# Ends of the attention groups dealt between the next chunk's k steps on all engines, modulation pieces spread evenly, four x buffers in the head

### What does this kernel compute?

```python
# D_MODEL 2048, SEQ 512, HEAD_DIM 128, 8 + 8 heads
mod = silu(c) @ w_ada + b_ada                       # 2048 x 12288
sh1, sc1, g1, sh2, sc2, g2 = split(mod, 6)
h = rms_norm(x, norm1_w) * (1 + sc1) + sh1
z = h @ w_in                                        # 2048 x 7176
qa, ka, va, fa, qb, kb, vb, gb = split(z)
log_f = log_sigmoid(fa + forget_bias)
o_a = forgetting_attention(rms(qa), rms(ka), va, log_f)
o_b = retention(rotate(qb), rotate(kb), vb)
o_b = rms_norm(o_b, ret_norm_w) * silu(gb)
x = x + g1 * (concat(o_a, o_b) @ w_out)             # 2048 x 2048
h2 = rms_norm(x, norm2_w) * (1 + sc2) + sh2
x = x + g2 * hierarchical_moe(h2, ...)              # top 2 of 32 experts
```

### What does the change do?

The last pieces of each group are issued after single k steps of the next group's first chunk (fox_tail, ret_tail, gate_first, gate_rest, take_gated), on ScalarE, VectorE and TensorE alike; for the last retention group they lie in the first chunk of the output projection, whose rounding of the head outputs is cut in parts of four. The turned sums of w_ada all use PSUM banks 4 and 5, and the pieces are dealt evenly by a table: 16 over chunks 8 to 18, 32 over 19 chunks, 40 over 31 and 40 over 29. In the head, x has four buffers, loaded by SyncE's queue between the first pieces of w_ada. The loops of the retention groups and of the output projection are unrolled on the compute engines.

```diff
--- before.py
+++ after.py
-        square_out = at("square_out", [P, D], F32, 61440)
+        x_st = at("x_st", [P, TT, D], F32, 61440)
...
-        x_st = at("x_st", [P, 2, D], F32, B0 + 49152)
+        square_out = at("square_out", [P, D], F32, B0 + 49152)
...
-        def extra_pieces(g, c):
-
-            return 2 if g == 0 or c % 3 == 2 else 1
+        pieces, group_at = {}, {}
+        next_piece = 0
+        for stage, (c0, c1, count) in enumerate(((WC, 18, KT), (0, 18, 2 * KT), (0, 30, 40), (0, 28, 40))):
+            base = next_piece
+            for c in range(c0, c1 + 1):
+                end = base + count * (c - c0 + 1) // (c1 - c0 + 1)
+                if next_piece // KT != end // KT:
+                    end = end // KT * KT
+                    group_at[stage, c] = end // KT - 1
+                pieces[stage, c] = range(next_piece, end)
+                next_piece = end
+            assert next_piece == base + count
+        assert next_piece == 2 * GROUPS * ADA_BODY and len(group_at) == next_piece // KT
...
+                    if g == 0 and n < TT:
+                        sp.dma_start(x_st[:, n, :], x_rows[n]).then_inc(x_in[n], 16)
+                    if 8 * a + n in (6, 8, 10, 12):
+                        load_w(w_in, FOX_COL[0], 4 * m + (8 * a + n - 6) // 2, 0)
...
-                    for _ in range(extra_pieces(g, c)):
-                        load_ada(j, ADA_BODY * g, ADA_GROUPS * g)
-                        j += 1
-            with sp.Fori(0, GROUPS) as g:
+                    load_ada(g, c)
+            for g in range(GROUPS):
                 for c in range(RET_W):
                     load_w(w_in, RET_COL[c // WC] + COLS * g, c, GROUPS * FOX_W + RET_W * g)
-                    load_ada(c, ADA_BODY * (GROUPS + g), ADA_GROUPS * (GROUPS + g))
+                    load_ada(GROUPS + g, c)
+            w_first = GROUPS * (FOX_W + RET_W)
+            for c in range(2):
+                load_w(w_out, 0, c, w_first)
...
-            with sp.Fori(0, N_OUT) as n:
+            for c in range(2, WC):
+                load_w(w_out, 0, c, w_first)
+            with sp.Fori(1, N_OUT) as n:
...
-                if t + 2 < TT:
-
-                    pool.wait_ge(xt_done, 4 * (t + 1))
-                    pool.dma_start(x_st[:, t % 2, :], x_rows[t + 2]).then_inc(x_in[t % 2], 16)
...
-            square_x(0)
-            square_x(1)
-            norm_x(0)
-            norm_x(1)
-            take_xt(0)
-            square_x(2)
-            take_xt(1)
-            square_x(3)
-            norm_x(2)
-            norm_x(3)
-            take_xt(2)
-            take_xt(3)
+            for t in range(TT):
+                square_x(t)
+                if t > 0:
+                    norm_x(t - 1)
+            norm_x(TT - 1)
+            for t in range(TT):
+                take_xt(t)
...
+            def fox_tail(g, c):
+
+                if c == 0:
+                    attention_act(6, g)
+                if c == 1:
+                    take_z(v_sb, FOX_CHUNKS * g + 2)
+                    attention_act(7, g)
+                if c == 2:
+                    attention_act(8, g)
+                if c in (4, 5):
+                    if c == 4:
+
+                        act.wait_ge(stage_free, g + 1)
+                    for h in (2 * (c - 4), 2 * (c - 4) + 1):
+                        act.wait_ge(pv_done, HG * g + h + 1)
+                        act.activation(o_stage[:, h, :], psum[:, 4 + h, :], ACT.Copy).then_inc(o_out, 1)
...
-                attention_act(6, g)
-                attention_act(7, g)
-                take_z(v_sb, z0 + 2)
-                attention_act(8, g)
-
-                act.wait_ge(stage_free, g + 1)
-                for h in range(HG):
-                    act.wait_ge(pv_done, HG * g + h + 1)
-                    act.activation(o_stage[:, h, :], psum[:, 4 + h, :], ACT.Copy).then_inc(o_out, 1)
-            with act.Fori(0, GROUPS) as g:
+
+            def gate_first(g):
+
+                for t in range(TT):
+                    wait_z(act, Z_RET + RET_CHUNKS * g + 3, t)
+                    act.activation(zst[:, t, :], psum[:, t, :], ACT.Exp, scale=-1.0).then_inc(gate_out, 1)
+
+            def gate_rest(g):
+
+                for n in range(2):
+                    tiles = slice(2 * n, 2 * n + 2)
+                    act.wait_ge(gate_out, TT * g + 2 * n + 2)
+                    act.activation(zst[:, tiles, :], zst[:, tiles, :], ACT.Ln, bias=ones[:, :]).then_inc(gate_log, 1)
+                for n in range(2):
+                    tiles = slice(2 * n, 2 * n + 2)
+                    act.wait_ge(gate_log, 2 * g + n + 1)
+                    act.activation(zst[:, tiles, :], zst[:, tiles, :], ACT.Exp, scale=-1.0).then_inc(gate_exp, 1)
+
+            def take_gated(g, h):
+
+                act.wait_ge(ot_done, HG * g + h + 1)
+                act.activation(ret_out[:, h, :], psum[:, 4 + h, :], ACT.Copy,
+                               scale=head_cols[:, 2 + HG * g + h:3 + HG * g + h]).then_inc(ot_out, 1)
+
+            for g in range(GROUPS):
                 z0 = Z_RET + RET_CHUNKS * g
                 for c in range(RET_W):
                     round_w(c, GROUPS * FOX_W + RET_W * g, GROUPS * FOX_W // WRING + RET_W // WRING * g)
+                    if g == 0:
+                        fox_tail(GROUPS - 1, c)
+                    else:
+                        if c == 0:
+                            gate_first(g - 1)
+                        if c == 1:
+                            gate_rest(g - 1)
+                        if c in (4, 5):
+                            take_gated(g - 1, 2 * (c - 4))
+                            take_gated(g - 1, 2 * (c - 4) + 1)
...
+            def round_heads(first, last):
+
+                for k in range(first, last):
+                    if k in (0, 5, 10):
+                        act.wait_ge(o_in[k // 5], 16)
+                    if k == 12:
+                        act.wait_ge(ot_out, 1 + HG * GROUPS)
+                    act.activation(act_hi[:, k, :], head_out(k), ACT.Copy).then_inc(act_rounded, 1)
+
+            round_w(0, w_first, w_first // WRING)
+            gate_first(GROUPS - 1)
+            round_heads(0, 4)
+            round_w(1, w_first, w_first // WRING)
+            gate_rest(GROUPS - 1)
             act.wait_ge(modT_done, 1)
             act.activation(mod_rows_sb[:, :], psum[0:64, 5, 0:P], ACT.Copy).then_inc(modT_out, 1)
-            w_first = GROUPS * (FOX_W + RET_W)
-
-            for k in range(KT):
-                if k % 4 == 0:
-                    round_w(k // 4, w_first, w_first // WRING)
-                if k in (0, 5, 10):
-                    act.wait_ge(o_in[k // 5], 16)
-                if k == 12:
-                    act.wait_ge(ot_out, 1 + HG * GROUPS)
-                act.activation(act_hi[:, k, :], head_out(k), ACT.Copy).then_inc(act_rounded, 1)
-            for c in range(WRING, WC):
+            round_w(2, w_first, w_first // WRING)
+            round_heads(4, 8)
+            round_w(3, w_first, w_first // WRING)
+            round_heads(8, 12)
+            for c in (4, 5):
+                round_w(c, w_first, w_first // WRING)
+            for h in range(HG):
+                take_gated(GROUPS - 1, h)
+            round_heads(12, 16)
+            for c in (6, 7):
...
-                    if g == 1 and k in (5, 8, 11, 14):
-                        split_w((k - 5) // 3, 0)
+                    if g == 1 and k in (9, 11, 13, 15):
+                        split_w((k - 9) // 2, 0)
...
+                    if g > 0 and c < 2:
+                        (gate_first, gate_rest)[c](g - 1)
...
+            def split_heads(first, last):
+
+                for k in range(first, last):
+                    dve.wait_ge(act_rounded, KT + k + 1)
+                    dve.tensor_tensor(act_lo[:, k, :], head_out(k), act_hi[:, k, :].bitcast(F32), ALU.subtract).then_inc(act_split, 1)
+
+            split_w(0, w_first)
+            gate_first(GROUPS - 1)
+            split_heads(0, 4)
+            split_w(1, w_first)
+            gate_rest(GROUPS - 1)
+            split_w(2, w_first)
+            split_heads(4, 8)
+            split_w(3, w_first)
+            split_heads(8, 12)
+            split_w(4, w_first)
+            split_w(5, w_first)
+            split_heads(12, 16)
+            for c in (6, 7):
...
-            turn_x(0)
-            turn_x(1)
-            turn_x(2)
+            for t in range(TT):
+                turn_x(t)
             sum_ada0(0)
-            turn_x(3)
             sum_ada0(1)
...
+            def fox_tail(g, step):
+
+                if step == 1:
+                    attention_transpose(UNITS // 2 - 1, g)
+                if 4 <= step <= 7:
+                    h = step - 4
+                    if h == 0:
+
+                        pe.wait_ge(z_out, TT + TT * FOX_CHUNKS * (g + 1))
+                        pe.wait_ge(pt_out, 2 + UNITS * (g + 1))
+                    for i in range(TT):
```

(162 more changed lines are left out.)

54 lines of the change are left out of this document (22 added, 32 removed).

### What does the profiler show before the change?

One profiled execution on the slowest core, in us unless ns is written; L12 is line 12 of the kernel. 1 busy time (PEld: TensorE's weight loads), 2 busy tenths in 40 slices (PEclk: granted clock), 3 DMA queues, 4 the chain that ended last, 5 costly groups with the idle time before them and its releaser, 6 DMA issues.

```text
span 2245.8 us, 26491 instructions
## 1 busy us (share of the span) xinstructions
PE 1987.2 (88%) x9063; PEld 1186.4 (53%) x9063; DVE 1210.5 (54%) x1313; ACT 474.4 (21%) x704; POOL 111.5 (5%) x169
## 2 busy tenths in 40 slices
PE   2578889989998999799968999999999999989997
PEld 2457678768776878688753333333333333333332
DVE  5857646646545555633382555554555455544555
ACT  4322232242223221522210111111111111111111
POOL 2000000000001000110010000000000000000000
PEclk8689999999998999899978999999999999999998
DMA  9836535526444644472356999999999999999995
GB/s 377 303 146 205 188 131 188 206 76 220 165 167 138 213 140 160 166 237 94 118 223 265 412 411 406 404 410 399 401 403 411 404 407 402 410 398 402 400 414 237
DMA packets 134034, 632.07 MB, mean 281 GB/s; under 512 B 14128, under 2 KB 14232, under 8 KB 80336
## 3 DMA queue, kind: packets, MB, share of 16 engines
q1 hardware_dynamic: 126064, 598.78, 69.3%
q0 software_dynamic: 7904, 32.42, 4.3%
HBM read 628.49 MB, written 12.62 MB: 285 GB/s over the span
## 4 chain that ended last, share of the span: by engine, by line
PE 52%; DMA 33%; DVE 8%; issue 3%; ACT 2%; POOL 1%; SPq 1%; DVEq 0%; POOLq 0%; ACTq 0%
DMA m_raw<-in_w 31%; PE psum L1439 10%; PE psum L1441 10%; PE psum L1440 10%; PE psum L1712 8%; PE psum L1701 3%; DVE ada_acc L1030 2%; PE psum L1740 2%; DMA ada_raw<-in_w_ada 2%; PE psum L1548 1%; PE psum L1488 1%; PE psum L1597 1%; PE psum L1585 1%; DVE h L1270 1%; PE psum L1469 1%
## 5 line engine op out<-in xcount | busy, mean ns | idle before, releaser
L1712 PE MATMUL psum<-m_raw,xT 128*64 128x512 f32 x1056 | 514.0, 606 | 69.9 <-DMA m_raw<-in_w 59.5
L1713 PE MATMUL psum<-m_raw,xT 128*64 128x512 f32 x1056 | 516.5, 608 | 0.0
L1439 PE MATMUL psum<-w_hi,act_hi 128*128 128x512 f32 x1152 | 464.6, 403 | 38.1 <-DVE w_lo L1013 14.7
L1441 PE MATMUL psum<-w_hi,act_lo 128*128 128x512 f32 x1152 | 453.5, 394 | 0.0
L1440 PE MATMUL psum<-w_lo,act_hi 128*128 128x512 f32 x1152 | 453.1, 393 | 0.0
L1371 DVE TENSOR_TENSOR x<-x,psum 128x1024 f32<-128x1024 f32 x264 | 322.1, 1221 | 204.4 <-PE psum L1701 204.3
L1013 DVE TENSOR_TENSOR w_lo<-w_raw,w_hi 128x1024 fp32r<-128x1024 f32 x144 | 176.2, 1224 | 269.1 <-ACT w_hi L771 266.7
L1712 PEld LDWEIGHTS psum<-m_raw,xT 128*64 128x64 f32 x1056 | 122.2, 136 | 324.3 <-issue 322.1
L1439 PEld LDWEIGHTS psum<-w_hi,act_hi 128*128 128x128 f32 x1152 | 219.3, 190 | 92.0 <-issue 19.6
L1441 PEld LDWEIGHTS psum<-w_hi,act_lo 128*128 128x128 f32 x1152 | 218.8, 190 | 47.6
L1440 PEld LDWEIGHTS psum<-w_lo,act_hi 128*128 128x128 f32 x1152 | 219.6, 191 | 44.3
(11 more groups left out here) (266 smaller groups left out, 1500.6 us busy)
## 6 DMA issues: line engine op xcount, KB each, us to landing
m_raw<-in_w SPq DMA_DIRECT2D x396, 1024.0 KB, 23.5
ada_raw<-in_w_ada SPq DMA_DIRECT2D x128, 512.0 KB, 3.6
w_raw<-in_w_in SPq DMA_DIRECT2D x112, 512.0 KB, 4.8
ada_raw<-in_w_ada SPq DMA_DIRECT2D x32, 1024.0 KB, 9.0
w_raw<-in_w_out SPq DMA_DIRECT2D x32, 512.0 KB, 4.1
x_st<-in_x POOLq DMA_DIRECT2D x4, 1024.0 KB, 8.6
x<-in_x POOLq DMA_DIRECT2D x4, 1024.0 KB, 11.1
h_dram<-h POOLq DMA_DIRECT2D x4, 1024.0 KB, 7.4
```

What stands on the lines that cost most here:

```text
L1439: mm(psum[:, t, :], act_hi[:, k, tok], wh, start=k == 0, stop=False)
L1441: m = mm(psum[:, t, :], act_lo[:, k, tok], wh, start=False, stop=k == KT - 1)
L1712: mu = mm(psum[0:SLOTS, 4, :], xT[:, k, :], m_raw[c][:, cols], start=k == 0, stop=k == KT - 1)
L1713: mv = mm(psum[SLOTS:P, 4, :], xT[:, k, :], m_raw[c + 1][:, cols], start=k == 0, stop=k == KT - 1)
```

### What were the times without the change?

| | before |
|---|---|
| time, median of 3 | 2243.88 us |
| the profiled execution's own time | 2247.36 us |
| its span | 2245.8 us |
| PE busy | 1987.2 us (88%) |
| DVE busy | 1210.5 us (54%) |
| ACT busy | 474.4 us (21%) |
| DMA, mean over the span | 281 GB/s |

### What was predicted before the run?

Up to the experts TensorE was taken to bound the kernel, the experts behind it their weights' loads; 2243.9 - 40 (group ends) - 8 (head) = 2196 us, range 2178 to 2216.

### Faster or slower?

Change in run time: -1.7%.

| | before | changed |
|---|---|---|
| time, median | 2245.70 us (4 runs, 2243.54 to 2249.82) | 2208.41 us (4 runs, 2205.78 to 2211.42) |
| the profiled execution's own time | 2247.36 us | 2205.78 us |
| its span | 2245.8 us | 2204.2 us |
| PE busy | 1987.2 us | 1969.5 us |

The ratio is 0.9831, with a 95% interval of 0.9806 to 0.9856: the kernel is 1.7% faster, 32 to 44 us.

What follows compares the result with a forecast made beforehand.

Steps and rivals of the forecast that it cites:

- Ends, 40 us: At the four group ends, TensorE's idle 34.2 us and slow-clock 13.5 us, 47.7 at most, mostly go; 40 us gained.
- 8 us back for PSUM banks and for the first rounded head outputs: At the group ends, 8 us with their clock stay: PSUM banks await copying or gating, output projection awaits rounded head outputs.
- Head, 8 us: In the head, TensorE waits 32.9 us for VectorE's sums; four x buffers remove VectorE's 10.2 us rounding wait; 8 us gained.
- The other side: In each first chunk, tail pieces hold back rounded weights; 12 us lost at four ends, about 2292 us; slower given 0.04.
- time saved ahead of the experts comes out of the end: Experts are bound by weight loads starting at fixed points of the attention part, so time taken out there shortens the whole.

### Why was the prediction right, and which steps of it missed?

The prediction was 2196 us, 40 us from the ends of the groups and 8 us from the head, with a range of 2178 to 2216 us. Measured were 2208 us from 2246, a ratio of 0.9831 (0.9806 to 0.9856).

**The main cause.** The kernel is faster because the ends of the attention groups (the last transposes, products with V, gates and turnings of a group) no longer stand between the chunks. With all four put back and the rest of the change kept, the kernel took 2237.7 us, ratio 0.9958 (0.9942 to 0.9975), against 2208.4 us and 0.9831: 28.5 us of the 38 that were gained. TensorE's idle time in four windows of 22 to 33 us around the ends is 34.2 us in the kernel before, 3.9 in the changed one and 34.1 with the ends put back. The ends are worth as much with more pieces of w_ada in the first group: with 32 there and the ends dealt the ratio is 0.9837, and with the head's part of the change alone, ends and pieces as before, it is 0.9956, 27 us apart.

**Ends, 40 us: right in mechanism, and one cost missed.** The step read idle time and lowered clock at the four ends as 47.7 us and kept 8 us back for PSUM banks and for the first rounded head outputs. In the windows 30.3 of the 34.2 us of idle time went and the clock rose from 0.78 to 0.92 up to 1.00, so even less was kept back. By the stretches from chunk to chunk, with the wait named next taken out, the ends are worth 34 us against the kernel before and 48 us against the kernel with them put back. What the step failed to see is a load that was hidden beside the first output chunk, that of g1_row, the row with which VectorE multiplies each output chunk. It used to be issued 27 us before VectorE wanted it and landed 4 us ahead. GpSimd stores the last gated heads, which the end makes, and fetches four tiles of x before the row. With the end dealt into the chunk itself, these are issued 36 us sooner than before (915.3 for 951.7 us), but the row is wanted 58 us sooner (924.0 for 982.3 us); VectorE stood 19.3 us for it and TensorE 17.1 us. With the row's load (and the store it is read from) moved ahead of the store of the heads, the kernel took 2198.9 us, ratio 0.9777 (0.9757 to 0.9797), and TensorE's wait fell to 7.6 us, then ended by the last tile of x. The measured time lies 12 us above the prediction, and 9.5 us by the medians, 12 by the ratios, go with the row. The diff does not touch GpSimd's queue there; the time of need of what it loads moved all the same.

That the time still came out in the range is in part luck: 19.3 us were lost that no term had, and the ends (against the kernel with them put back) and the head gave more than their 40 and 8 us.

**Head, 8 us: right, a little small.** The first chunk's copy starts 11.5 us sooner. VectorE's wait for a rounding behind the tiles of x (10.2 us) went, and that for w_ada grew by 3 us and not more. With the head's part alone the kernel took 2240.0 us, ratio 0.9956 (0.9939 to 0.9973), or 9.9 us less.

**Pieces dealt evenly: not priced, and worth nothing that can be told in sum.** The prediction left this part out without a reason, and that it came out right is luck. The first forgetting group has 16 pieces of w_ada instead of 32, and its second and third chunks took 117.8 us instead of 135.7. A few of these 18 us are a copy that comes earlier in the new order; with 32 pieces and the new order the same chunks took 133.1 us, so the pieces themselves give 15 us. The later groups pay: with the ends put back, the stretches from there to the output took 22.6 us more than in the kernel before (65.0 for 62.2 us, 53.3 for 47.1, 65.1 for 59.4, 66.6 for 61.0, 163.4 for 157.4, less 3.7 us in two others). Of these, 14 us stand in the stretches with the ends and are the same by which the ends are worth 48 and not 34 us, so they can't be counted on both sides. In the times of the whole kernel, with the ends standing, head, pieces and unrolled loops together have the ratio 0.9958, the head alone 0.9956; with the ends dealt, the kernel with 32 pieces in the first group took 2212.2 us, ratio 0.9837 (0.9817 to 0.9857), not to be told from the change as it is; between those two traces the later groups give back 8.7 of the 15.3 us.

Part of that payment has a place: in the second retention group VectorE takes a turned sum ahead of the rotation of the same chunk, stands 4.45 us for TensorE's turning, and TensorE then waits 5.0 us for the rotation. With the rotation put first, its wait went and the chunk fell from 61.4 to 55.2 us. In the second forgetting group VectorE stands 4.24 us ahead of a norm in the same way, but TensorE's wait behind it is for a split weight (3.2 us), and with the norm put first nothing was gained (52.2 to 54.2 us). What both swaps do to the whole time is unclear (2204.3 us, ratio 0.9794, 0.9771 to 0.9817). The rest of the payment was not taken apart.

**The other side** was to be a tail piece that holds back the next rounded weights in each first chunk. It did not come: in the two windows around the ends of the forgetting groups TensorE has no idle time at all, and around those of the retention groups 1.4 and 2.5 us. And as the prediction had it, time saved ahead of the experts comes out of the end: from the first product with g1_row on the kernel takes 1261.0 us, and took 1263.5.

Why the clock belongs in such a sum can be read off neighbouring matmuls in the changed kernel, in TensorE's timeline right after its wait of 17.05 us and where it is at full rate again:

```profile
944.10 0.77 PE L1506 MATMUL psum<-w_hi,act_hi 128*128 128x512 f32 x1 [17.05 <-DVE psum L1312]
944.66 0.63 PE L1507 MATMUL psum<-w_lo,act_hi 128*128 128x512 f32 x1
945.09 0.63 PE L1508 MATMUL psum<-w_hi,act_lo 128*128 128x512 f32 x1
...
948.65 0.39 PE L1507 MATMUL psum<-w_lo,act_hi 128*128 128x512 f32 x1
948.88 0.40 PE L1508 MATMUL psum<-w_hi,act_lo 128*128 128x512 f32 x1
```

After the idle stretch two matmuls start 0.43 us apart (the 1.2 GHz level), and from 948.65 us on 0.23 us apart (the 2.4 GHz level). The Trainium skill, page "TensorE: Matmul & The Clock Gate", section "What's actually happening", puts it so: "the default state is throttled, and activity releases the throttle". This trace agrees.

### What carries over to other kernels?

When a serial stretch is dealt into the work behind it, list every load that is issued during or after it, on every queue, and compare its issue and landing with the new time of need, also on engines that the change leaves alone; a load that landed 4 us ahead of its use was waited for by 19 us once the stretch lay inside the chunk that needed it. Work of an engine that waits for another engine (here the taking of a turned sum) is a suspect when it is queued ahead of what that other engine needs next: swapping the two took 6 us off one chunk here, and cost 2 us at another, where the wait behind it was for something else. Before side work is dealt more evenly over stages, look for slack in the stages that get more of it: here one stage gained 15 us, and in the time of the whole kernel nothing of it could be told.

### What did the runs show of the hardware?

The same row of 1 MB (one DRAM row repeated on 128 partitions, GpSimd's queue) landed 6.9 us after its issue when only a small store stood before it in that queue, and 24.4 us after its issue behind four tiles of 1 MB and two other such rows, in a stretch (920 to 940 us) where all engines together moved 390 to 440 GB/s. In the kernel before and in the one with the ends put back, in the same company, it took 23.5 and 22.3 us. What stood ahead of it counted for more than its own transfer.
